# Three-pass projections for five more chunks of a two-layer recurrent mixer

**Trace summary.** The page is one execution under the profiler, slowest core; times in us unless marked ns, Lnnn a source line. Parts: engine busy times, 40 slices in busy tenths (PEclk is TensorE's granted clock), DMA queues, the critical chain, the costliest instruction groups (busy, mean ns, idle before and its releaser), DMA issues.

```text
span 331.1 us, 7371 instructions
## 1 busy us (share of the span) xinstructions
PE 307.8 (93%) x2982; PEld 269.4 (81%) x2982; DVE 247.4 (75%) x529; ACT 121.2 (37%) x242; POOL 44.9 (14%) x81
## 2 busy tenths in 40 slices
PE   4999999999898999799999999999989999979991
PEld 3688887888698989688988888888868889968990
DVE  3588599979889797668559536585979989756644
ACT  5252110185223312594215501028323440278421
POOL 3005850007000011142000000000700002012000
PEclk9999999999999999999999999999999999999997
DMA  7989723421255527099925563352225553926703
GB/s 272 296 262 353 254 97 129 126 102 67 83 156 174 159 62 264 5 132 306 400 83 174 169 245 99 126 148 81 69 79 189 167 148 61 326 33 115 239 2 131
DMA packets 43602, 52.84 MB, mean 160 GB/s; under 512 B 21040, under 2 KB 22640, under 8 KB 43568
## 3 DMA queue, kind: packets, MB, share of 16 engines
q1 hardware_dynamic: 40400, 45.71, 42.7%
q0 software_dynamic: 1728, 6.29, 8.2%
q10 hardware_dynamic: 1440, 0.37, 0.6%
HBM read 47.31 MB, written 4.72 MB: 157 GB/s over the span
## 4 chain that ended last, share of the span: by engine, by line
PE 72%; DVE 16%; ACT 4%; DMA 4%; issue 2%; POOL 0%; DVEq 0%; POOLq 0%
PE pr L584 28%; PE pr L929 9%; PE pr L623 3%; PE pr L624 3%; PE pr L625 3%; DMA w_lo<-in_w_out 3%; PE pr L645 3%; PE wk L756 2%; PE pr L909 2%; PE wk L727 2%; PE wk L825 2%; DVE att L1552 1%; DVE x_lo L1267 1%; PE wk L760 1%; DMA parm<-in_par 1%
## 5 line engine op out<-in xcount | busy, mean ns | idle before, releaser
L584 PE MATMUL pr<-h,wring 128*128 128x264 f32 x480 | 112.3, 390 | 0.0
L584 PEld LDWEIGHTS pr<-h,wring 128*128 128x128 f32 x480 | 89.6, 190 | 17.4 <-issue 1.5
L625 PE MATMUL pr<-x_hi,g_lo 128*128 128x264 f32 x112 | 31.7, 283 | 0.0
L929 PE MATMUL pr<-a_hi,w_hi 128*128 128x264 f32 x96 | 27.7, 289 | 0.8 <-DMA w_lo<-in_w_out 0.8
L1148 ACT ACTIVATE zs<-pr 128x264 f32<-128x264 f32 x16 | 6.2, 390 | 59.9 <-PE pr L625 51.2
L929 PE MATMUL pr<-a_hi,w_lo 128*128 128x264 f32 x96 | 27.2, 284 | 0.0
L929 PE MATMUL pr<-a_lo,w_hi 128*128 128x264 f32 x96 | 27.2, 283 | 0.0
L623 PE MATMUL pr<-x_hi,g_hi 128*128 128x264 f32 x88 | 26.1, 297 | 0.0
L624 PE MATMUL pr<-x_lo,g_hi 128*128 128x264 f32 x88 | 25.0, 285 | 0.0
L625 PEld LDWEIGHTS pr<-x_hi,g_lo 128*128 128x128 f32 x112 | 21.1, 188 | 0.0
L1274 DVE TENSOR_TENSOR g_lo<-wring,g_hi 128x512 fp32r<-128x512 f32 x24 | 17.4, 754 | 3.2 <-ACT g_hi L1053 3.2
(11 more groups left out here) (309 smaller groups left out, 639.9 us busy)
## 6 DMA issues: line engine op xcount, KB each, us to landing
wring<-in_w_in SPq DMA_DIRECT2D x100, 256.0 KB, 3.5
wring<-in_w_out SPq DMA_DIRECT2D x20, 256.0 KB, 5.7
w_hi<-in_w_out POOLq DMA_DIRECT2D x6, 512.0 KB, 5.0
w_lo<-in_w_out POOLq DMA_DIRECT2D x6, 512.0 KB, 5.9
x<-in_xt SPq DMA_DIRECT2D x2, 528.0 KB, 4.6
out_y<-h SPq DMA_DIRECT2D x4, 264.0 KB, 2.1
ss<-in_hg_in SPq DMA_DIRECT2D x2, 512.0 KB, 3.9
qm<-sample_values SPq DMA_DIRECT2D x8, 128.0 KB, 3.0
```

The lines of the kernel that those rows point to most:

```text
L584: mm = nc.tensor.matmul(ring_bank(layer, i)[:, 0:TT], wring[:, slot, n, :], h[:, k, :], start=(k == 0), stop=(k == KT - 1))
L625: mm = nc.tensor.matmul(bank, g_lo[:, slot, n, :], x_hi[:, k, :], start=False, stop=(k == KT - 1))
L929: mm = nc.tensor.matmul(ring_bank(layer, i)[:, 0:TT], w[:, j % WSLOTS, n, :], a[:, k, :], start=(first and n == 0 and p == 0), stop=(not f ...
```

**Starting point.**

| what | value |
|---|---|
| median of 3 runs | 333.92 us (331.76 to 334.05) |
| the profiled execution: its own time / its span | 332.89 us / 331.1 us |
| TensorE busy | 307.8 us (93%) |
| TensorE weight loads | 269.4 us (81%) |
| VectorE busy | 247.4 us (75%) |
| ScalarE busy | 121.2 us (37%) |
| GpSimd busy | 44.9 us (14%) |
| mean granted TensorE clock | 0.993 |
| chain that ended last, by engine | PE 72%, DVE 16%, ACT 4%, DMA 4%, issue 2% |
| plain projection line L584 in that chain | 28% of the span |

**Computes.**

```python
h = rmsnorm(x, p['norm_w'])
proj = jnp.einsum('bld,dn->bln', h, p['w_in']).astype(f32)
(s5_u, s5_z, hg_q, hg_f, hg_i, hg_z, gla_q, gla_k, gla_v, gla_lr, gla_z,
 ret_q, ret_k, ret_v, ret_z) = jnp.split(proj, offs, axis=-1)
y_s5, s5_re, s5_im = s5_branch(s5_u, ...)
o_hg, hg_new = gated_chunk_scan(hg_q, 1 - f, hg_i, log_f, hg0)
o_gla, gla_new = gated_chunk_scan(gla_q * GLA_DK ** -0.5, gla_k, gla_v, g_gla, gla0)
o_ret, ret_new = retention_chunk_scan(rotary(ret_q), rotary(ret_k) * RET_DK ** -0.5, ret_v, ret0)
mix = jnp.concatenate([y_s5 * silu(s5_z), y_hg * silu(hg_z), y_gla * silu(gla_z), y_ret * silu(ret_z)], axis=-1)
out = jnp.einsum('bln,nd->bld', mix, p['w_out'])
x = x + out
```

**Patch.** The three-pass form begins at chunk C_RK (12) instead of NP (17): RK, GV0, GV1, RV0 and RV1 are now split too, in both layers. The high parts get other places (`three_hi`). The split of the input (`input_high`, `input_low`) moves ahead, and the S5 chunk angles are computed ahead of the five levels instead of behind them. The helpers of the gates are renamed and count chunks from THREE. The output squares of the last two heads move to `tok`, and the scratch of `accurate_sines` to another part of `lev`.

```diff
+THREE = C_RK
...
-        g_hi = [g_own[:, :, :]] + [over(f"g_hi{n + 1}", k3, 3, KH, P)[:, n, :, :] for n in range(3)]
+        lev_hi = over("lev_hi", lev, 6, KH, P)
+        qm_hi = over("qm_hi", qm, 4, KH, P)
+        k_hi = over("k_hi", k3, 1, KH, P)
...
+        def three_hi(j):
+            if j % 4 == 3:
+                return k_hi[:, 0, :, :] if j >= 2 * NP else qm_hi[:, 3, :, :]
+            return (g_own[:, :, :], lev_hi[:, 4, :, :], lev_hi[:, 5, :, :])[j % 4]
...
# TensorE
-                    elif i < NP:
+                    elif i < THREE:
                         project(layer, i)
-                    elif i == NP:
-                        project_first_gate(layer)
+                    elif i == THREE:
+                        project_first_three(layer)
                     else:
-                        project_gate(layer, i)
+                        project_three(layer, i)
...
# ScalarE
+            def chunk_high(layer, i):
+                for j in (2 * i, 2 * i + 1):
+                    slot = three_slot(layer, j)
+                    act.wait_ge(w_in_sem[slot], 16 * ((layer * 2 * RCH + j) // RING + 1))
+                    if j == 2 * NP:
                         act.wait_ge(q4_ready, layer + 1)
+                    if i >= THREE + 2:
                         act.wait_ge(*((proj_done, layer * NCH + i - 1) if j % 2 else (half_done, layer * (NCH + KT) + i - 1)))
+                    step(fn(three_hi(j), wring[:, slot, :, :], ACT.Copy), ghi_ready)
...
                 evac(layer, C_I1, v[:, 1, :])
+                input_high(layer)
                 s5_in_rows(layer, C_U0, 0)
+                chunk_high(layer, C_RK)
                 s5_in_rows(layer, C_U1, 1)
+                chunk_high(layer, C_GV0)
                 evac(layer, C_RQ, r2[:, 0, :])
                 evac(layer, C_RK, r2[:, 1, :])
+                chunk_high(layer, C_GV1)
                 turned(layer, 0, 4, vt[:, :, 0:2, :])
...
                 evac(layer, C_GV0, v[:, 2, :])
+                chunk_high(layer, C_RV0)
                 s5_turned(layer)
                 use_silu()
                 act.wait_ge(angles_ready, layer + 1)
                 sines(sinc, cosc)
-                input_high(layer)
                 evac(layer, C_GV1, v[:, 3, :])
-                gate_high(layer, NP)
+                chunk_high(layer, C_RV1)
                 evac(layer, C_RV0, v[:, 4, :])
+                chunk_high(layer, NP)
                 turned(layer, 3, 4, vt[:, :, 2:4, :])
-                gate_high(layer, NP + 1)
                 evac(layer, C_RV1, v[:, 5, :])
+                chunk_high(layer, NP + 1)
...
# VectorE
             def input_low(layer):
-                dve.wait_ge(proj_done, layer * NCH + NP)
+                dve.wait_ge(proj_done, layer * NCH + THREE)
...
                 step(tt(qk[:, 2, 0:TP], q3[:, 2, 0:TP], k3[:, 2, 0:TP], ALU.mult), qk_ready)
+                s5_chunk_angles(layer)
...
                 for n in range(NL):
+                    if n == NL - 1:
+                        chunk_low(layer, C_RK)
+                        input_low(layer)
                     level_operands(layer, n + 1)
                     level_scores(layer, n)
...
                     if n in (3, 4):
                         s5_b(layer, n - 3)
-                s5_chunk_angles(layer)
+                chunk_low(layer, C_GV0)
+                chunk_low(layer, C_GV1)
                 rotary(layer)
+                chunk_low(layer, C_RV0)
                 s5_within(layer)
-                gate_low(layer, NP)
+                chunk_low(layer, C_RV1)
                 s5_scan(layer)
-                gate_low(layer, NP + 1)
+                chunk_low(layer, NP)
                 diagonal(layer)
-                input_low(layer)
                 s5_scan_end(layer)
```

More of the change, by code:

```diff
@@ L175, in build @@
         kvb = flat_qm.rearrange("p (t c b) -> p t c b", t=4, b=NS)
-        osq = [lev[:, a * TT:(a + n) * TT].rearrange("p (g t) -> p g t", g=n) for a, n in ((0, 4), (KT, 2))]
         att = sb("att", 2, 4, 2, P)
@@ L181, in build @@
         tok = sb("tok", 18 * P)
+        osq = [lev[:, 0:4 * TT].rearrange("p (g t) -> p g t", g=4), tok[:, 0:2 * TT].rearrange("p (g t) -> p g t", g=2)]
         vt = tok[:, 0:12 * P].rearrange("p (b t c) -> p b t c", b=2, t=6)
@@ L406, in ring_slot, with three_slot, split_count @@
             return ring_use(layer, j) % RING
[L408 to L412, removed]
+        def three_slot(layer, j):
+            return (layer * 2 * RCH + j) % RING
+        def three_hi(j):
+            if j % 4 == 3:
+                return k_hi[:, 0, :, :] if j >= 2 * NP else qm_hi[:, 3, :, :]
+            return (g_own[:, :, :], lev_hi[:, 4, :, :], lev_hi[:, 5, :, :])[j % 4]
+        def split_count(layer, j):
+            return layer * 2 * (NCH - THREE) + j - 2 * THREE + 1
         def part_ready(eng, n, k):
@@ L586, in product, with project_first_three @@
                     mm.then_inc(done if half else half_done, 1)
-            def project_first_gate(layer):
-                ring_free(pe, layer, NP)
+            def project_first_three(layer):
+                ring_free(pe, layer, THREE)
                 use[0] += 2
-                bank = ring_bank(layer, NP)[:, 0:TT]
+                bank = ring_bank(layer, THREE)[:, 0:TT]
                 pe.wait_ge(xhi_ready, layer * 2 + 2)
                 for k in range(KT):
[L595 to L598, removed]
+                    j = 2 * THREE + k // KH
+                    if k % KH == 0:
+                        pe.wait_ge(ghi_ready, split_count(layer, j))
+                    nc.tensor.matmul(bank, three_hi(j)[:, k % KH, :], x_hi[:, k, :], start=(k == 0), stop=False)
@@ L599, in project_first_gate @@
                 for k in range(KT):
[L600 to L603, removed]
+                    j = 2 * THREE + k // KH
+                    if k % KH == 0:
+                        pe.wait_ge(glo_ready, split_count(layer, j))
+                    nc.tensor.matmul(bank, g_lo[:, three_slot(layer, j), k % KH, :], x_hi[:, k, :], start=False, stop=False)
@@ L604, in project_first_gate @@
                 for k in range(KT):
[L605 to L612, removed]
+                    j = 2 * THREE + k // KH
+                    if k % KH == 0:
+                        pe.wait_ge(xlo_ready, layer * 2 + k // KH + 1)
@@ L614, in project_gate, with project_three @@
+                    mm = nc.tensor.matmul(bank, three_hi(j)[:, k % KH, :], x_lo[:, k, :], start=False, stop=(k == KT - 1))
+                    if k % KH == KH - 1:
+                        mm.then_inc(proj_done if k == KT - 1 else half_done, 1)
+            def project_three(layer, i):
                 ring_free(pe, layer, i)
@@ L617, in project_gate @@
                 for half in range(2):
-                    j = 2 * (i - NP) + half
-                    pe.wait_ge(glo_ready, layer * 2 * NZ + j + 1)
-                    hi, slot = g_hi[j % GSLOTS], gate_slot(layer, j)
+                    j = 2 * i + half
+                    pe.wait_ge(glo_ready, split_count(layer, j))
+                    hi, slot = three_hi(j), three_slot(layer, j)
                     for n in range(KH):
@@ L997, in _ @@
                         ret_means(layer)
-                project_gate(layer, NCH - 1)
+                project_three(layer, NCH - 1)
                 head_norms(layer)
@@ L1042, in input_high @@
                     step(fn(x_hi[:, half, :], h[:, half, :], ACT.Copy), xhi_ready)
[L1044 to L1049, removed]
+            def chunk_high(layer, i):
[3 more added lines that the diff above has]
+                    if j == 2 * NP:
                         act.wait_ge(q4_ready, layer + 1)
-                    if j >= GSLOTS:
+                    if i >= THREE + 2:
                         act.wait_ge(*((proj_done, layer * NCH + i - 1) if j % 2 else (half_done, layer * (NCH + KT) + i - 1)))
-                    step(fn(g_hi[j % GSLOTS], wring[:, slot, :, :], ACT.Copy), ghi_ready)
+                    step(fn(three_hi(j), wring[:, slot, :, :], ACT.Copy), ghi_ready)
             def norm(n):
@@ L1197, in _ @@
                 sines(sinc, cosc)
-                input_high(layer)
                 evac(layer, C_GV1, v[:, 3, :])
-                gate_high(layer, NP)
+                chunk_high(layer, C_RV1)
                 evac(layer, C_RV0, v[:, 4, :])
+                chunk_high(layer, NP)
                 turned(layer, 3, 4, vt[:, :, 2:4, :])
-                gate_high(layer, NP + 1)
                 evac(layer, C_RV1, v[:, 5, :])
+                chunk_high(layer, NP + 1)
                 silu(layer, NP)
-                gate_high(layer, NP + 2)
+                chunk_high(layer, NP + 2)
                 turned(layer, 4, 4, vt[:, :, 4:6, :])
                 silu(layer, NP + 1)
-                gate_high(layer, NP + 3)
+                chunk_high(layer, NP + 3)
                 s5_evac(layer, 0)
                 silu(layer, NP + 2)
```

(38 more changed lines are left out.)

**Predicted.** TensorE was taken to bound most of the kernel, with VectorE nearly as full where the change acts. Layer 1's +3 us, layer 0's +4 and 1 to 2 given back later made about +5: 339.0 us, 8 in 10 between 332.0 and 344.5.

**After the run.** Slower: a run takes 3.9% more time than it did.

| what | before | after |
|---|---|---|
| median | 333.55 us (331.76 to 334.05) | 346.16 us (344.88 to 348.38) |
| ratio | | 1.039 (1.0354 to 1.0426) |
| profiled execution: its own time / its span | 332.89 / 331.1 us | 346.04 / 344.2 us |
| TensorE busy / not busy within the span | 307.8 / 23.3 us | 309.9 / 34.3 us |
| VectorE busy | 247.4 us | 259.6 us |

What follows compares the result with a forecast made beforehand.

Steps and rivals of the forecast that it cites:

- A chunk in three passes saves TensorE 0.83 us (3.76 plain, 2.93 from the pace of its k tiles): On TensorE, five chunks in each of two layers get shorter, giving back 10 x 0.83 = 8.3 us.
- The S5 angles cost nothing in VectorE's wait for the first level: On VectorE, the angles move into the 3.73 us in which it waits for level 0, at no cost.
- In layer 1 TensorE waits some 4 us for GV0's low part, and rotary starts 4.5 us later: After layer 1's transposes TensorE idles until GV0's low part lands at about 228.7; rotary begins near 234, not 229.54.
- TensorE's way from the scan's inputs to the S5 outputs gets some 2 us shorter: Behind rotary in layer 1, TensorE's way shortens by some 2 us, also because x's split no longer waits for a chunk.
- The nets, +3 us in layer 1 and +4 in layer 0: Loss per layer: +3 us in layer 1, about +4 in layer 0, where VectorE had no idle time in the levels.
- The forecast's own terms for layer 1 (4.5 + 1.3 - 2): Layer 1: rotary 4.5 us later, RV0 and RV1 ahead of the scan +1.3, way to S5 outputs some 2 shorter.
- Later stages give back 1 to 2 us, as VectorE is further ahead: Later stages run as before and return 1 to 2 us because VectorE is further ahead there.
- The way to the other side (the work fits into VectorE's holes): VectorE is not late for GV0, most of 8.3 us stays, about 327 us; faster by over 1% had 0.17.

**Why the prediction was right in its direction and too small.**

The kernel took 346.16 us where 339.0 were forecast, above the range that ended at 344.5. A chunk in three passes needs a low part, a subtraction of its weights that VectorE makes, and VectorE works in a fixed order. The main cause of the loss is where two of the new low parts, those of chunks GV0 and RV1, stand in that order, with the drop of TensorE's clock behind the waits that this makes. With nothing but these two moved to other places, the kernel took 330.9 us: 15.3 us less, and less than the 333.9 of the kernel before. The amount of VectorE's work was the same. (The diagonal products below are those that TensorE makes behind VectorE's last read of the scan's inputs, just ahead of chunk RV1.)

- **A chunk in three passes saves TensorE 0.83 us (3.76 plain, 2.93 from the pace of its k tiles)**: too much. From its start to the next product GV1 took 3.76 us before and 3.12 after at full clock, 0.64 less, as its first k tile takes longer than the others; RV0 took 3.67 and 3.02. Ten chunks save some 6 us, not 8.3. Behind the waits a k tile took 0.66 us instead of 0.37, so GV0 took 4.6 us in layer 1 (232.85 to 237.45), longer than as a plain product.
- **The S5 angles cost nothing in VectorE's wait for the first level**: right. Moved alone they left the time at 333.79 against 333.22 us (ratio 1.002, 0.9999 to 1.0041).
- **In layer 1 TensorE waits some 4 us for GV0's low part, and rotary starts 4.5 us later**: right in the cause, and in the size partly by luck. It waited 3.37 us, and from the first level to rotary the layer lost 4.9 us. But the last S5 table, behind which the low part was made, ended 3.1 us later than before (counted from the first level) and not 4.6: RK's low part and the input's took 3.7 us, as the forecast's own rows have it, and VectorE's idle time before the last level got 0.5 us shorter. Then GV0 ran for 4.6 us where 2.93 were reckoned, with the clock at 0.76 in 233 to 240 us. The two errors nearly cancel. With that low part moved ahead of the last masked copy and table, the kernel took 338.57 us, 7.6 less.
- **TensorE's way from the scan's inputs to the S5 outputs gets some 2 us shorter**: in layer 1 this is the step that failed. The way took 16.3 us (254.10 to 270.37) instead of 15.1 (242.12 to 257.17), 1.2 longer. The forecast put the clock behind a new wait at nothing. After 3.27 us of waiting ahead of the diagonal products the clock was 0.59 in 255 to 262 us, the lower of its two levels (1.2 and 2.4 GHz) for most of it: the diagonal products took 3.20 us instead of 1.73, and RV1, from its start to the next product, 4.5 us instead of the 3.1 that it took with the clock up, together 2.8 of the 3.2 us between forecast and result. In layer 0, where the clock stayed full behind a wait of 3.25 us, the way did get 1.6 us shorter. With TensorE's waits filled by products that nobody reads, the clock stayed up in both layers and the kernel took 341.67 us, 4.5 us less. The Trainium skill's page "TensorE: Matmul & The Clock Gate", section "HAM oscillation — how this bites in real kernels", states that a TensorE left waiting for data between its blocks of work falls back to the slower clock and starts the next block cold; the trace agrees in layer 1, with 0.59 behind the wait, and not in layer 0, with 1.00.
- **The nets, +3 us in layer 1 and +4 in layer 0**: measured were +7.0 and +6.4. The forecast's own terms for layer 1 (4.5 + 1.3 - 2) add up to 3.8. Layer 0 had no sum of its own, and its +4 is the second step that failed: it lost 7.4 us up to rotary. In the kernel before, TensorE was further ahead of VectorE there: it began GV0 at 66.56, 2.0 us before VectorE ended the last S5 table at 68.5, where in layer 1 the two came at 222.68 and 222.8. So VectorE's delay showed in full, as waits of 1.32 us within RK and 2.81 us ahead of GV0, and the clock was 0.72 in 64 to 70 us and 0.79 in 70 to 78.
- **Later stages give back 1 to 2 us, as VectorE is further ahead**: wrong. From the S5 outputs on the two kernels run alike: the delay is 6.6 us there and 6.5 at the decay of the retention scores in layer 0, 13.2 and 13.1 in layer 1. In the kernel before, 59.5 of the last 72 us of the chain were already TensorE's.
- **The way to the other side (the work fits into VectorE's holes)**: not in this order, but most of it does fit. With both low parts moved it gave 330.9 us, not the 327 that was named for it.

The forecast's +5 and the +13 between the profiles thus differ by 4.0 us in layer 1, 2.4 in layer 0 and 1 to 2 in the later stages. How much is waiting and how much clock adds up only roughly. Filling gave 4.5 us on the changed kernel; on top of GV0's better order, filling the wait at the diagonal products gave only 1.7 where 3 to 4.5 were expected, and 0.68 us of the missing part is a pause of TensorE that the profile does not explain; the rest is open. With the three passes begun at GV1 only, so that RK and GV0 are plain, the kernel took 335.08 us: the wait at GV0 is gone, while the wait at the diagonal products, 3.2 us in either layer and 4.0 us more than before in both together, eats what TensorE saves, some 4 us.

**What to carry to other kernels.**

When a product is given an operand that another engine must make first, look at where that operand lands in the other engine's order, and at what stands ahead of it that the product used to cover: the same instructions took 346.2 or 330.9 us by the place of two of them. Price what follows a new wait of TensorE at both levels of its clock, since a wait of 3 us here made up to 3 us more behind it in one place and nothing in another. Take the cost of a chunk from its start to the next product, not from the pace in its middle: 0.83 us of saving was 0.64. An operand is best made just ahead of its use: RV1's, made ahead of the scan that all waited for, was needed only behind the diagonal products.

**What the runs showed of the hardware.**

- **The same wait, two outcomes.** In one execution of the changed kernel TensorE waited 3.25 us ahead of the diagonal products of layer 0 and 3.27 us ahead of those of layer 1. Behind the first the clock stayed at full level, behind the second it was 0.59:

```profile
95.00:101.00 6.00, 6.00 (x147) 4.92 (x152) 5.97 (x9) 1.25 (x3) 0.00 (x0) 1.00 0.32 98
...
255.00:262.00 7.00, 7.00 (x32) 5.52 (x31) 5.60 (x8) 0.00 (x0) 0.00 (x0) 0.59 0.20 75
```

With only GV0's low part moved, the clock fell behind both waits at this place (3.29 us, then 0.72 in 92 to 98 us; 3.24 us, then 0.72 in 250 to 256 us). With the three passes begun at GV1 it fell in layer 0 (3.23 us, then 0.75 in 90 to 96 us) and not in layer 1 (3.19 us, then 1.00 in 246 to 252 us). Among these six waits the length does not tell which way it goes.

- **The start varies.** Between 8 and 12 us, where all kernels do the same, the granted clock was 1.00 in four of the eight profiles (the kernel before among them) and 0.50 to 0.57 in the four others, and the first level of layer 0 began anywhere from 40.0 to 41.7 us. With the same instructions up to there, the changed kernel began it at 40.18 us and the one with GV0's low part moved at 41.72. Differences of a microsecond or so between single profiles need be no effect of an edit.
- **VectorE beside GpSimd.** A pair of low parts took 1.28 us alone (at 87.79 in the kernel before) and 2.87 us while GpSimd multiplied the sample states, as VectorE's timeline in layer 1 of the changed kernel shows:

```profile
248.80 1.42 DVE L1288 TENSOR_TENSOR g_lo<-wring,g_own 128x512 fp32r<-128x512 f32 x1
250.14 1.53 DVE L1288 TENSOR_TENSOR g_lo<-wring,lev_hi 128x512 fp32r<-128x512 f32 x1
```

and beside it GpSimd's:

```profile
246.50 4.62 POOL L1895 TENSOR_TENSOR ss<-ss,f 128x512 f32<-128x512 f32 x4
```

The Trainium skill's page "SBUF — State Buffer", section "Terms", states that VectorE and GpSimd share a pair of ports of which one holds the whole for its instruction while the other stands. The 1.42 and 1.53 us against 0.68 for the same subtraction fit that. So does layer 0 of the same kernel, where the GpSimd products ran from 86.67 to 90.86 us: the first subtraction of the pair began beside them and took 1.42 us, the second began behind them and took 0.68.

```profile
89.98 1.42 DVE L1288 TENSOR_TENSOR g_lo<-wring,g_own 128x512 fp32r<-128x512 f32 x1
91.33 0.68 DVE L1288 TENSOR_TENSOR g_lo<-wring,lev_hi 128x512 fp32r<-128x512 f32 x1
```
